# The last expert item's rows and the down bias, added to the tokens by products in PSUM

**Profile.** One profiled execution on the slowest core, in us unless ns is written; L12 is line 12 of the kernel. 1 busy time (PEld: TensorE's weight loads), 2 busy tenths in 40 slices (PEclk: granted clock), 3 DMA queues, 4 the chain that ended last, 5 costly groups with the idle time before them and its releaser, 6 DMA issues.

```text
span 1550.3 us, 21091 instructions
## 1 busy us (share of the span) xinstructions
PE 1480.0 (95%) x6895; PEld 1014.1 (65%) x6895; DVE 1233.9 (80%) x1144; ACT 1003.3 (65%) x808; POOL 377.8 (24%) x306
## 2 busy tenths in 40 slices
PE   5989999995999999999999999999999999999995
PEld 5866654354666666666676676666666676676662
DVE  4233554235999999999999999999999999999995
ACT  4233444232677777777777777777777777777773
POOL 3002222001222222223333222222223333222221
PEclk8999999996999999999999999999999999999997
DMA  8200102417899999999999999999999999999954
GB/s 297 79 31 5 51 0 109 179 46 263 323 367 369 380 364 378 369 373 371 366 371 364 372 370 369 379 364 384 362 373 363 371 360 377 363 367 391 374 195 143
DMA packets 92842, 454.70 MB, mean 293 GB/s; under 512 B 11343, under 2 KB 11713, under 8 KB 60049
## 3 DMA queue, kind: packets, MB, share of 16 engines
q1 hardware_dynamic: 84288, 432.34, 72.8%
q0 software_dynamic: 8528, 22.04, 6.5%
HBM read 438.93 MB, written 20.12 MB: 296 GB/s over the span
## 4 chain that ended last, share of the span: by engine, by line
PE 79%; DVE 2%; ACT 1%; DMA 1%; issue 0%; POOL 0%; POOLq 0%; ACTq 0%; DVEq 0%
PE bank L672 70%; PE bank L635 4%; PE bank L666 3%; PE bank L687 1%; PE bank L624 0%; PE bank L539 0%; DMA sum_rows<-misc,row_idx 0%; PE bank L660 0%; PE bank L565 0%; DVE ring L1393 0%; PE bank L614 0%; PE bank L584 0%; DVE res L1387 0%; DMA ring<-sum_rows 0%; PE bank L570 0%
## 5 line engine op out<-in xcount | busy, mean ns | idle before, releaser
L672 PE MATMUL bank<-parts 128*96 128x512 f32 x3072 | 991.1, 397 | 2.2 <-ACT misc L917 2.2
L1162 DVE TENSOR_TENSOR low<-ring,parts 128x2048 fp32r<-128x2048 f32 x384 | 870.2, 2287 | 72.7 <-ACT parts L871 72.5
L871 ACT ACTIVATE parts<-ring 128x2048 fp32r<-128x2048 f32 x384 | 738.5, 1924 | 273.3 <-PE bank L672 273.2
L672 PEld LDWEIGHTS bank<-parts 128*96 128x96 f32 x3072 | 496.9, 162 | 223.1 <-issue 15.2
L672 PE MATMUL bank<-low,parts 128*96 128x512 f32 x1536 | 607.1, 395 | 0.0
L672 PEld LDWEIGHTS bank<-low,parts 128*96 128x96 f32 x1536 | 248.3, 162 | 99.2
L1491 POOL DMA_INDIRECT misc<-ffn_rows,tok_idx x32 | 79.7, 2492 | 641.6 <-DVE tok_idx L1252 641.6
L528 PE MATMUL bank<-parts 128*128 128x512 f32 (+4 forms) x888 | 153.5, 333 | 5.5 <-DVE parts L1009 2.8
L528 PEld LDWEIGHTS bank<-parts 128*128 128x128 f32 (+1 forms) x888 | 131.0, 194 | 30.9 <-DVE parts L1009 7.2
L1514 POOL DMA_INDIRECT gate_rows_sb<-gate_rows,gate_idx x32 | 87.7, 2741 | 25.0 <-POOL gate_idx L1511 25.0
L1009 DVE TENSOR_TENSOR parts<-ring,parts 128x512 fp32r<-128x512 f32 x40 | 29.5, 737 | 71.7 <-ACT parts L775 71.7
(11 more groups left out here) (202 smaller groups left out, 886.6 us busy)
## 6 DMA issues: line engine op xcount, KB each, us to landing
ring<-in_w_gu_dram SPq DMA_DIRECT2D x256, 1024.0 KB, 7.6
ring<-in_w_down_dram SPq DMA_DIRECT2D x128, 1024.0 KB, 7.1
ring<-in_w_in_dram SPq DMA_DIRECT2D x6, 2048.0 KB, 9.2
ring<-in_w_out_dram SPq DMA_DIRECT2D x1, 4096.0 KB, 12.9
res<-in_x_dram SPq DMA_DIRECT2D x4, 512.0 KB, 5.6
sum_rows<-misc SPq DMA_DIRECT2D x4, 512.0 KB, 12.6
ffn_rows<-ring SPq DMA_DIRECT2D x4, 512.0 KB, 2.8
ring<-sum_rows SPq DMA_DIRECT2D x4, 512.0 KB, 5.1
```

The costliest lines, as they stand in the source:

```text
L672: mm = pe.matmul(out_bank[0:SLOTS, :], lhs[:, x_half, k, :], w[:, q * 512:(q + 1) * 512], start=(start and n == 0), stop=(stop and n == 2))
L871: act.activation(stage[:, g % STAGES, :, :], src, ACT.Copy).then_inc(hi_done, step_of(it, g))
L1162: v.tensor_tensor(dst, src, stage[:, g % STAGES, :, :].bitcast(F32), ALU.subtract).then_inc(lo_done, step_of(it, g))
```

**Old kernel.**

| what | us |
|---|---|
| time, median of 3 runs (lowest, highest) | 1555.05 (1552.16, 1557.49) |
| the profiled execution: its time, its span | 1552.14, 1550.3 |
| TensorE, VectorE, ScalarE, GpSimd busy | 1480.0, 1233.9, 1003.3, 377.8 |
| the four loads of the sum, issue to landing: shortest, median, longest | 3.2, 5.2, 7.0 |
| issues of the four loads: first, last (start) | 1533.1, 1534.4 |
| the last scaling on VectorE: start, length | 1546.00, 1.28 |

**Computes.**

```python
def expert_block(args):
    xb, e = args
    hid = clamped_swiglu(xb @ w_gu[e] + b_gu[e])
    return hid @ w_down[e] + b_down[e]

ys = lax.map(expert_block, (xs, block_expert)).reshape(cap, d)
ys = ys * slot_gate[:, None]
y = jax.ops.segment_sum(ys, slot_tok, num_segments=n + 1)[:n]
h = h + y
return rms_norm(h, g_final)
```

**Change tried.** The last item's rows no longer go through `sum_rows`. A matrix `match` of 128 rows holds, in rows 0 to 95, a one where the slot's token is the column's token, and in rows 96 to 127 the gates of each token by expert. `ys_bias` holds the last item's scaled rows in rows 0 to 95 (scaled half by ScalarE, half by VectorE) and `b_down` in rows 96 to 127. Eight products of 128 rows, one to each of eight banks, give bias and last rows at once. SyncE loads the sum after the scatter before; VectorE adds the four tiles to `res` first, then scales its half, then adds the eight banks.

```diff
 # SyncE
-            sp_.wait_ge(pair_used, through(full, PAIRS - 1, GU_PAIRS))
+            sp_.wait_ge(pair_used, full * PAIRS + PAIRS)
             sp_.dma_start(g_final_b, ...).then_inc(final_in, 16)
-            sp_.wait_ge(y_out, full * 16 + 48)
+            sp_.wait_ge(y_out, full * 16 + 32)
             for i in range(NT):
                 sp_.dma_start(expert_sum[i], sum_rows[i * P:(i + 1) * P, :]).then_inc(sum_in[i], 16)
 # TensorE
+            pe.wait_ge(bd_in, 16)
+            pe.wait_ge(match_ready, 1)
+            pe.wait_ge(last_left, 1)
             for m in range(2 * NT):
-                if m >= 4:
-                    pe.wait_ge(base_ready, m - 3)
-                pe.matmul(banks[m % 4][:, :], gates_T[:, m // 2, :], b_down_sb[:, (m % 2) * 512:(m % 2 + 1) * 512],
+                if m == 1:
+                    pe.wait_ge(last_right, 1)
+                pe.matmul(banks[LAST_BANKS[m]][:, :], match[:, (m // 2) * P:(m // 2 + 1) * P], ys_bias[:, (m % 2) * 512:(m % 2 + 1) * 512],
                           start=True, stop=True).then_inc(bias_done, 1)
 # ScalarE
-            act.activation(ys, down_banks, ACT.Copy, scale=slot_gate[:, 0:1]).then_inc(ys_ready, 1)
-            act.activation(rs[:, NT:NT + 1], eps_t[:, :], ACT.Sqrt)
+            act.activation(ys[:, 0:512], down_banks[:, 0:512], ACT.Copy, scale=slot_gate[:, 0:1]).then_inc(last_left, 1)
             for i in range(NT):
-                act.wait_ge(final_sum, i + 1)
+                act.wait_ge(base_ready, 2 * (i + 1))
 # VectorE
+            v.tensor_copy(slot_g[:, 2:3], row_tab[:, bass.ds(trip + 1, 1)]).then_inc(picked, 1)
+            v.tensor_scalar(match[0:SLOTS, :], token_no[0:SLOTS, :], slot_g[:, 2:3], None, ALU.is_equal).then_inc(match_ready, 1)
...
+            for i in range(NT):
+                combine(i)
+            v.wait_ge(final_sum, NT)
...
+            v.tensor_scalar(ys[:, 512:D], down_banks[:, 512:1024], slot_gate[:, 0:1], None, ALU.mult).then_inc(last_right, 1)
             v.wait_ge(final_in, 16)
             for i in range(NT):
-                combine(i)
+                for n in range(2):
+                    m = 2 * i + n
+                    v.wait_ge(bias_done, m + 1)
+                    o = res[:, i, n * 512:(n + 1) * 512]
+                    v.tensor_tensor(o, banks[LAST_BANKS[m]][:, :], o, ALU.add).then_inc(base_ready, 1)
                 if i >= 1:
                     finish(i - 1)
 # GpSimd
             weigh(trip, one, bass.ds(trip, 1), bass.ds(trip + 1, 1))
-            scatter(two)
```

More of the change, by code:

```diff
@@ L168, in build @@
         b_router_b = view(ring, at, E); at += E
[L169 to L172, removed]
+        dense = view(ring, at, NT, E)
+        dense_wide = [view(ring, at + (i + 1) * E - P, P) for i in range(NT)]; at += NT * E
+        assert KEYS * E + P <= D + KD * E
+        token_no = view(ring, at, T); at += T
+        match = view(ring, at, T); at += T
+        assert SLOTS + E == P
         LATE = at
@@ L193, in build @@
         hid = view(misc, at, FF, rows=SLOTS); at += FF
+        ys_bias = view(misc, at, D)
         ys = view(misc, at, D, rows=SLOTS); at += D
@@ L280, in build @@
         sig_done, hid_ready, sel_ready = sem("sig_done"), sem("hid_ready"), sem("sel_ready")
+        bd_in, tokens_ready, picked, match_ready, last_left, last_right = (
+            sem("bd_in"), sem("tokens_ready"), sem("picked"), sem("match_ready"), sem("last_left"), sem("last_right"))
         ys_ready, y_out = sem("ys_ready"), sem("y_out")
@@ L376, in build @@
         AHEAD = 2
+        LAST_BANKS = (0, 1, 2, 3, 6, 7, 4, 5)
         EARLY_UPPER = ((0,), (1, 2), (3,), ())
@@ L422, in _ @@
             sp_.dma_start(w_router_sb, w_router[0].rearrange("(k p) e -> p k e", p=P)).then_inc(late_in, 16)
-            sp_.dma_start(b_down_sb, b_down[0]).then_inc(late_in, 16)
             for g in range(6):
@@ L429, in _ @@
             sp_.wait_ge(outp, 2 * NT)
+            sp_.dma_start(ys_bias[SLOTS:P, :], b_down[0]).then_inc(bd_in, 16)
             for g in range(6, KD):
@@ L619, in router @@
                 if i == 0:
-                    pe.wait_ge(late_in, 64)
+                    pe.wait_ge(late_in, 48)
                 if i >= 1:
@@ L712, in _ @@
                     for i in range(NT):
-                        mm = pe.transpose(banks[6][0:E, i * P:(i + 1) * P], dense[:, i, :], ident[:, :])
+                        mm = pe.transpose(banks[6][:, i * P:(i + 1) * P], dense_wide[i], ident[:, :])
                     mm.then_inc(dense_turned, 1)
@@ L954, in _ @@
                     outputs_out(trip)
-            act.wait_ge(pair_used, through(trip, PAIRS - 1, GU_PAIRS))
+            act.activation(rs[:, NT:NT + 1], eps_t[:, :], ACT.Sqrt)
             act.wait_ge(y_out, trip * 16 + 32)
             act.wait_ge(slot_gate_ready, trip + 2)
-            act.activation(ys, down_banks, ACT.Copy, scale=slot_gate[:, 0:1]).then_inc(ys_ready, 1)
-            act.activation(rs[:, NT:NT + 1], eps_t[:, :], ACT.Sqrt)
+            act.wait_ge(pair_used, through(trip, PAIRS - 1, GU_PAIRS))
+            act.activation(ys[:, 0:512], down_banks[:, 0:512], ACT.Copy, scale=slot_gate[:, 0:1]).then_inc(last_left, 1)
             for i in range(NT):
-                act.wait_ge(final_sum, i + 1)
+                act.wait_ge(base_ready, 2 * (i + 1))
                 if i >= 1:
@@ L1162, in lower @@
                 v.tensor_tensor(dst, src, stage[:, g % STAGES, :, :].bitcast(F32), ALU.subtract).then_inc(lo_done, step_of(it, g))
-            v.wait_ge(late_in, 64)
+            v.wait_ge(late_in, 48)
             for i in range(NT):
@@ L1340, in _ @@
                     v.wait_ge(dense_turned, 1)
-                    v.tensor_copy(gates_T, banks[6][0:E, :].rearrange("p (a b) -> p a b", b=P)).then_inc(dense_ready, 1)
+                    v.wait_ge(tokens_ready, 2)
+                    v.tensor_copy(match[SLOTS:P, :], banks[6][SLOTS:P, :]).then_inc(dense_ready, 1)
             prepare(2)
@@ L1376, in _ @@
                 lower(trip, g, GU_PAIRS)
[L1377 to L1383, removed]
+            v.tensor_copy(slot_g[:, 2:3], row_tab[:, bass.ds(trip + 1, 1)]).then_inc(picked, 1)
+            v.wait_ge(picked, 1)
+            v.tensor_scalar(match[0:SLOTS, :], token_no[0:SLOTS, :], slot_g[:, 2:3], None, ALU.is_equal).then_inc(match_ready, 1)
             def combine(i):
@@ L1394, in finish @@
                                        op0=ALU.mult, op1=ALU.mult).then_inc(final_ready, 1)
+            for i in range(NT):
+                combine(i)
+            v.wait_ge(final_sum, NT)
+            v.wait_ge(y_out, trip * 16 + 32)
+            v.wait_ge(slot_gate_ready, trip + 2)
+            v.wait_ge(pair_used, through(trip, PAIRS - 1, GU_PAIRS))
+            v.tensor_scalar(ys[:, 512:D], down_banks[:, 512:1024], slot_gate[:, 0:1], None, ALU.mult).then_inc(last_right, 1)
             v.wait_ge(final_in, 16)
             for i in range(NT):
-                combine(i)
+                for n in range(2):
[3 more added lines that the diff above has]
+                    v.tensor_tensor(o, banks[LAST_BANKS[m]][:, :], o, ALU.add).then_inc(base_ready, 1)
                 if i >= 1:
@@ L1535, in _ @@
                                  bounds_check=last_row, oob_is_err=True, compute_op=ALU.add).then_inc(y_out, 16)
+            g.iota(match.bitcast(I32), pattern=[[1, T]], base=0, channel_multiplier=0).then_inc(tokens_ready, 1)
+            g.wait_ge(tokens_ready, 1)
+            g.tensor_copy(token_no, match.bitcast(I32)).then_inc(tokens_ready, 1)
             gather(1, 2)
```

**Predicted.** The prediction took the tail's chain of waits as the bound, with only the tail changed: 4.1 us gained at full clock, 1 us at half, a middle of 2.9, so 1555.05 - 2.9 = 1552.2 us, range 1548.5 to 1556.0.

**After the run.** About level: a run takes 0.26% less time than it did.

The changed kernel takes 1551.99 us (median of 12 runs, 1546.17 to 1554.88) against 1555.44 us (12 runs, 1552.16 to 1557.89): a ratio of 0.9974, 95% interval 0.9963 to 0.9984. The forecast was 1552.2 us.

The account below looks back on a forecast made before the run.

Parts of the forecast that it names:

- The scatter leaves the path: Tail: the last scatter (5.22 us) leaves the chain; the one before lands at 1520.3, loads can run under the last products.
- The fourth load and VectorE's order: Tail: fourth load lands near 1528.7, its addition ends at 1530.0; only then VectorE scales its half, until 1530.7.
- The gain at full clock: Tail: first tile's banks added 5.2 us sooner; two 0.69 additions per tile replace one of 1.24, leaving some 4.1 us.
- The cost of the clock: Tail: TensorE idles from about 1527.5 to 1530.7; at half clock a product took 1.7 us, cutting the gain.
- the bound of 1 us: Tail's low case: all seven remaining products run at half clock, the last ends at 1542.6, gain 1 us.
- a middle chosen between 1 and 4.1: Tail: gain taken as 2.9 us, between all remaining products at half clock (1 us) and full clock (4.1 us).

Follow-up runs that it names:

- the second comparison: The changed kernel run again, unaltered, for a second trace, beside the kernel before (1556.3 us): 1552.5 us, ratio 0.9968 (0.9955 to 0.9982).

**Why the forecast of a small gain held, and where its terms were off.**

The forecast was 1552.2 us, 2.9 us less; measured was 1551.99 us, 3.4 us less (ratio 0.9974, 0.9963 to 0.9984).

**The main cause.** The time fell by only 3.4 us because the change puts a new wait where it takes one away. It frees the tail (from the last down product to the end) of the last scatter and lets the sum's four loads run under the last down products. But VectorE scales its half of the last rows only after all four loaded tiles are added. TensorE idles 3.5 us for it, its clock goes from 1.00 to 0.50, and the first three products behind the wait, those of the first two tiles, come at about 2.1, 1.7 and 1.7 us. So the tail fell only from 24.5 us to 23.4. With four idle products (their results are overwritten) filling the wait the clock stayed at 1.00, the products came every 0.86 us and the tail was 20.4 us. With VectorE's half scaled after its second addition the wait was gone as well: the tail was 17.8 us and the time 1548.4 us, against 1552.5 us for the changed kernel measured beside it.

So the scheme could take 6.7 us from the old tail, and the first trace of the change shows 1.1 of them. 2.6 us lie between the traces with TensorE kept busy and without the wait, and 3.0 between the first trace and the one with TensorE kept busy. These 3.0 aren't the clock alone. VectorE's half was ready 5.8 us after the last down product in the first trace and 5.0 with TensorE kept busy, where the loads landed sooner, which leaves 2.1 for the clock; but the idle products also held the next product some 0.6 us. An estimate of the clock's cost in the first trace is therefore 2.1 to 2.7 us.

**The scatter leaves the path.** The forecast took the last scatter and the loads behind it out of the tail. They did leave it: the remaining scatter was done 5.5 us before the last down product ended. What the forecast didn't see is that the scatter alone held up little. In the kernel before, VectorE's last addition of a bias bank was

```profile
1534.79 0.69 DVE L1382 TENSOR_TENSOR res<-bank,res 128x512 f32<-128x512 f32 x1 [1.01 <-PE bank L758]
```

and ended only 0.75 us before the first load of the sum landed (1536.23). With the scatter left out of that kernel, the last item's rows missing from the result, the tail went from 24.5 to 23.5 us: the eight bias products, the last of them at half clock, held VectorE almost as long.

**The fourth load and VectorE's order.** The forecast had VectorE's fourth addition end about 4 us after the last down product, from a landing some 8 us after the first issue. It was 4.9 us, and the landing 9.2 us after the first issue (1522.13 to 1531.30). The mechanism was right and the size short by about 1 us. In the three other traces with the loads this early the longest took 6.1 to 7.1 us instead of 7.8.

**The gain at full clock.** The forecast had the first tile complete 5.2 us sooner and said 4.1 us of that would remain at full clock. With TensorE kept busy in the wait the tail was 24.5 - 20.4 = 4.1 us shorter. That the figures agree is chance. The forecast's own terms, 2 x 0.69 in place of 1.24 for the three tiles behind the first, cost 0.4 us and leave 4.8; no row gives the 1.1 that it took off. In the trace a tile's two additions took 1.28 us together against 1.22 for the one before. The first tile was complete 4.3 us sooner, some 0.6 of the missing 0.9 being the idle products' own, and 0.3 were lost behind it. Without the idle products' delay some 4.7 would have remained (an estimate).

**The cost of the clock.** Here a step failed: "If the seven remaining products all run at half clock, the last ends at 1542.6 and the gain is 1 us." It lets the gain hang on the end of the last product. In the trace only three products were slow, the clock was full again from about 1539.6, and still the tail's gain was just 1.1 us. The end hung on the products of the first two tiles: from the second tile's last addition on, VectorE took 2.59 us to add and scale a tile, the last product ended at 1542.83, and VectorE came to its tile only at 1543.65. From the second tile's last addition to the end it was 11.2 to 11.3 us in both traces of the changed kernel and in the one with TensorE kept busy, while that addition ended 12.1, 10.5 and 9.2 us after the last down product. Three slow products cost about 0.85 us each and VectorE's half came 0.9 late; taken from 4.8 that leaves 1.3 to 1.4, an estimate near the 1.1 measured. So the bound of 1 us met the trace by way of other terms. Seven slow products, reckoned from where TensorE went on (three in 5.50 us from 1533.55, four more at 1.71), would have ended at 1545.9, 18.2 us after the last down product where the forecast had 16.8, and nothing of the gain would have been left.

A second trace had two slow products and a tail of 21.8 us, a gain of 2.7. The forecast of 2.9 was a middle chosen between 1 and 4.1, not worked out, the lower end hung on the wrong event and the upper on a sum that doesn't come out; that the time came out 0.2 us from it is luck.

The Trainium skill, in "TensorE: Matmul & The Clock Gate", section "HAM oscillation — how this bites in real kernels", describes a TensorE that waits for a DMA between its products, is throttled in the wait and starts the next ones cold. This case's trace agrees for a wait on VectorE: a granted clock of 1.00 before the idle 3.52 us, 0.50 behind it.

**What stays open.** The medians differ by 3.4 us, and by 3.8 in the second comparison; the two traces of the change have tails 1.1 and 2.7 us shorter. The difference of 1 to 2 us isn't located. The last down product ended between 1525.8 and 1530.1 in the six traces without an order by kernel, and the trace of before was of an execution (1552.14 us) at the low end of its runs; whether its tail is often longer than 24.5 us isn't known. Filling the wait gained 1.3 us in the medians (1551.2 against 1552.5) with overlapping intervals, so the clock's cost in the typical execution is open too. No run tried the early additions of the loaded tiles by themselves, so their part in the gain is argued from the schedule.

**What to carry to other kernels.**

When a transfer is taken off the end of a kernel, first ask what else ends within a microsecond of it: here the removed scatter alone was worth 1.0 us of its 5.2. Put the operation that TensorE waits for ahead of work that waits for loads, in the program order of the engine that does it; moving VectorE's scaling ahead of two additions was worth 4.1 us in the medians of one comparison (1552.5 to 1548.4; the intervals of their ratios to the kernel before, 0.9955 to 0.9982 and 0.9934 to 0.9964, just overlap). And price a wait of TensorE with the products behind it too: after 2.8 us of idling two of them ran at half clock in one trace, after 3.5 us three in the other, and VectorE waited for each.

**What the runs showed of the hardware.**

In the kernel before, TensorE was busy without a gap with float32 products of 32 rows when its clock fell: granted 1.00 up to 1529, 0.95 over the next 2 us and 0.50 from 1531, with 2.00 of 2.00 us busy in each stretch up to 1533. With its last scatter left out the clock fell during these products as well (1.00 up to 1535, 0.58, then 0.50). Eight products of the same length with 128 rows, also without a gap and for 7.10 us, kept it at 1.00 in the kernel that scales VectorE's half earlier. What about the 32-row products lets the clock fall, no run here isolates.

GpSimd's small gather of gates landed after 5.9 us in the changed kernel, where it was in flight beside the four loads of the sum, and after 3.5 us in the kernel before, where it wasn't. All four traces with the loads beside it had 5.9 to 6.2 us, both without them 3.5; that the loads are the cause is likely, but no run separates it. ScalarE's half waited for these gates and started 0.5 us behind the last down product. That cost nothing in the changed kernel, since VectorE's half came later.
